# Two transformer blocks in one kernel: compressed weights ahead of index scores, last heads scaled ahead of modulation factors, another bank for transposes, a half tile split sooner

## The edit

Five moves in the lists of instructions and in the bank plan; no arithmetic is added. (1) VectorE makes the compressed attention's masked weights before the index scores, not after them. (2) After the 24 units VectorE scales the last heads first and makes `gain2` and `gg` afterwards; the copy of the reciprocals into `coef` goes, since the reciprocal is written there. (3) The fourth group of transposes `h3T` goes to bank 2, not to bank 0. (4) ScalarE makes the high parts of the second half tile of `out2` before `mixed_high(2)`. (5) The casts `iota16` and `iota4` move from the start of the second block's input product to the place ahead of `mixed_normed(0)`.

```diff
@@ psum_plan
-    transposed("h3T")
+    for q in range(4):
+        group(("h3T", q), H3_BANK[q])
+    turn[0] += 4
...
+H3_BANK = (5, 6, 7, 2)
@@ scalar
             mixed_high(1)
+            high_parts(("out2", 0, 1))
             mixed_high(2)
             high_parts(("out2", 1, 1))
@@ vector, compressed attention
+            for tb in range(TB):
+                link(ts(wsc[:, tb, :], plain[:, tb, PL_WI:PL_WI + 4], IDX_SCALE, None, ALU.mult))
             for g in range(2):
                 ps = wait_full(dve, ("Sc", g))
...
             tt(sv, sv, cmax.unsqueeze(2).to_broadcast([P, 16, N_CMP]), ALU.subtract).then_inc(s_sc, 1)
 
+            dve.wait_ge(s_pc, 1)
+            link(nc.vector.tensor_reduce(lsum[:, 0:16], sv, AX.X, ALU.add))
             for tb in range(TB):
-                link(ts(wsc[:, tb, :], plain[:, tb, PL_WI:PL_WI + 4], IDX_SCALE, None, ALU.mult))
+                hs = slice(tb * HEADS, (tb + 1) * HEADS)
+                ins = tt(sv[:, hs, :], sv[:, hs, :],
+                         per_block("cmp01")[:, tb, :].unsqueeze(1).to_broadcast([P, HEADS, N_CMP]), ALU.mult)
+            ins.then_inc(s_pcz, 1)
+
             for tb in range(TB):
                 width = (tb + 1) * P
                 wait_read(dve, ("L", 2 * tb))
...
-            dve.wait_ge(s_pc, 1)
-            link(nc.vector.tensor_reduce(lsum[:, 0:16], sv, AX.X, ALU.add))
-            for tb in range(TB):
-                hs = slice(tb * HEADS, (tb + 1) * HEADS)
-                ins = tt(sv[:, hs, :], sv[:, hs, :],
-                         per_block("cmp01")[:, tb, :].unsqueeze(1).to_broadcast([P, HEADS, N_CMP]), ALU.mult)
-            ins.then_inc(s_pcz, 1)
@@ vector, after the 24 units
-            link(stt(gain2, mod[:, 32:40], 1.0, vall("g_pre_ffn"), ALU.add, ALU.mult))
-            link(tt(gg[:, 0:8], mod[:, 16:24], vall("g_post_mix"), ALU.mult))
-            nc.vector.memset(coef[:, 0:1], 0.0).then_inc(s_ggf, 1)
-
-            coefficients("dsa", None)
+            a = KINDS["dsa"]
+            link(nc.vector.reciprocal(coef, lsum[:, a:a + 16]))
             for tb in range(TB):
                 weighted("dsa", ("O", "dsa", tb), tb, 512, False)
                 nc.vector.memset(stat[:, 153 + tb:154 + tb], 0.0).then_inc(s_o, 1)
             low_parts(("out", 0, 0))
+            link(stt(gain2, mod[:, 32:40], 1.0, vall("g_pre_ffn"), ALU.add, ALU.mult))
+            tt(gg[:, 0:8], mod[:, 16:24], vall("g_post_mix"), ALU.mult).then_inc(s_ggf, 1)
             features_low("oT", None)
@@ vector, input product of the second block
             nc.vector.memset(coef[:, 0:1], 0.0).then_inc(s_mksq, 1)
-            link(nc.vector.tensor_copy(iota16[:, :], iota[:, 0:TOPK]))
-            link(nc.vector.tensor_copy(iota4[:, :, :], iota[:, :].unsqueeze(2).to_broadcast([P, P, 4])))
             link(nc.vector.memset(hqe, 0.0))
@@ vector, ahead of the mixed heads' norm
+            link(nc.vector.tensor_copy(iota16[:, :], iota[:, 0:TOPK]))
+            link(nc.vector.tensor_copy(iota4[:, :, :], iota[:, :].unsqueeze(2).to_broadcast([P, P, 4])))
             mixed_normed(0, ("hgo",))
```

## What the kernel has to compute

```python
def first_block(x, c, positions, w_ada, ..., w_out, w_up, w_down):
    mod = c @ w_ada[l] + b_ada[l]
    sh1, sc1, gt1, sh2, sc2, gt2 = jnp.split(mod, 6, axis=-1)
    h = rms_norm(x, g_pre_mix[l]) * (1.0 + sc1[:, None]) + sh1[:, None]
    ... = jnp.split(h @ w_in[l], splits, axis=-1)
    # three-way attention: compressed keys, chosen blocks, window
    # and attention over keys that an index score picks
...
def nsa_attention(...):
    s_c = jnp.einsum('bgrtd,bngd->bgrtn', q_t, k_cmp) * scale
    p_c = masked_softmax(s_c, mask_c)
    o_cmp = jnp.einsum('bgrtn,bngd->bgrtd', p_c.astype(v_cmp.dtype), v_cmp)
...
def dsa_attention(...):
    logits = jnp.einsum('bqhd,bsd->bqhs', qib, k_idx).astype(jnp.float32)
    score = jnp.einsum('bqh,bqhs->bqs', wb.astype(jnp.float32) * idx_scale, jax.nn.relu(logits))
    _, sel = lax.top_k(score, k_top)
...
def second_block(x, mem, ...):
    h = rms_norm_2(x, norm_mix_gain[l])
    sb_q, sb_k, sb_v, hg_q, hg_f, hg_i, hg_g, mem_q = jnp.split(h @ w_in[l], ...)
    mixed = jnp.concatenate([sb_o, hg_o, mem_o], axis=-1)   # each normed per head
    x = x + mixed @ w_out[l]
    x = x + peer_ffn(rms_norm_2(x, norm_ffn_gain[l]), ...)  # 16384 experts, top 16 per head
```

## The kernel as it stood

| what | value |
|---|---|
| time, median of 3 runs | 1515.25 us (1513.32 to 1517.54) |
| the profiled execution | 1512.21 us, its span 1510.4 us |
| PE (TensorE matmul) busy | 1419.9 us, 94% |
| POOL (GpSimd) busy | 981.9 us, 65% |
| DVE (VectorE) busy | 873.0 us, 58% |
| ACT (ScalarE) busy | 745.1 us, 49% |
| mean granted TensorE clock | 0.97 of full |
| chain of work that ended last | PE 65%, DVE 16%, POOL 3% of the span |

### Profiler output for the unedited kernel

The page is one execution under the profiler, slowest core; times in us unless marked ns, Lnnn a source line. Parts: engine busy times, 40 slices in busy tenths (PEclk is TensorE's granted clock), DMA queues, the critical chain, the costliest instruction groups (busy, mean ns, idle before and its releaser), DMA issues.

```text
span 1510.4 us, 23097 instructions
## 1 busy us (share of the span) xinstructions
PE 1419.9 (94%) x9108; PEld 1230.4 (81%) x9108; DVE 873.0 (58%) x1501; ACT 745.1 (49%) x1368; POOL 981.9 (65%) x710
## 2 busy tenths in 40 slices
PE   5798998999998899899999999999999999999998
PEld 2676777799786897679998999899997888888886
DVE  5655773555524786621889939999894343322222
ACT  2442223666445657444554464455554555555554
POOL 0567624566764553145899998778886777766675
PEclk9896899999999999999999999999999999999999
DMA  9442223455654332034544555555656666555552
GB/s 382 150 167 112 112 112 140 167 172 190 253 197 165 140 118 106 28 112 170 206 171 156 175 186 184 179 181 179 203 182 218 234 248 244 208 185 182 192 195 84
DMA packets 48588, 263.78 MB, mean 175 GB/s; under 512 B 5472, under 2 KB 14048, under 8 KB 19040
## 3 DMA queue, kind: packets, MB, share of 16 engines
q1 hardware_dynamic: 38272, 251.68, 46.3%
q10 hardware_dynamic: 10208, 10.63, 2.0%
HBM read 252.84 MB, written 9.44 MB: 174 GB/s over the span
## 4 chain that ended last, share of the span: by engine, by line
PE 65%; DVE 16%; POOL 3%; issue 1%; ACT 1%; PEld 0%; PEldq 0%; DVEq 0%; ACTq 0%
PE bank L1381 24%; PE bank L788 22%; PE bank L752 16%; DVE arena L2613 4%; DVE hotg L2613 4%; DVE arena L2609 3%; POOL v_lo L1912 3%; DVE hots L2609 2%; PE bank L1161 1%; DVE arena L2625 1%; DVE arena L2495 1%; PE bank L769 0%; DVE hT_lo L1969 0%; PEld bank L788 0%; PE bank L1327 0%
## 5 line engine op out<-in xcount | busy, mean ns | idle before, releaser
L1912 POOL TENSOR_TENSOR v_lo<-ring,v_hi 128x512 fp32r<-128x512 f32 x448 | 620.3, 1402 | 168.9 <-ACT v_hi L1812 160.4
L1904 POOL TENSOR_TENSOR v_lo<-ring,d_hi 128x512 fp32r<-128x512 f32 x213 | 294.7, 1395 | 303.5 <-ACT d_hi L1503 238.1
L1812 ACT CAST v_hi<-ring 128x512 fp32r<-128x512 f32 x512 | 315.4, 621 | 307.7 <-PE bank L1381 164.3
L752 PE MATMUL bank<-hT_hi,v_hi 128*128 128x256 f32 x1024 | 294.8, 288 | 5.4 <-POOL v_lo L1912 5.3
L752 PE MATMUL bank<-hT_lo,v_hi 128*128 128x256 f32 x1024 | 286.3, 280 | 0.0
L752 PE MATMUL bank<-hT_hi,v_lo 128*128 128x256 f32 x1024 | 286.1, 279 | 0.0
L1503 ACT CAST d_hi<-ring 128x512 fp32r<-128x512 f32 x236 | 144.0, 621 | 172.3 <-PE bank L788 148.9
L1381 PE MATMUL bank<-v_hi,mix_hi 128*128 128x512 f32 x512 | 202.5, 396 | 3.2 <-DVE mix_lo L2640 3.2
L1381 PE MATMUL bank<-v_hi,mix_lo 128*128 128x512 f32 x512 | 201.9, 394 | 0.0
L1381 PE MATMUL bank<-v_lo,mix_hi 128*128 128x512 f32 x512 | 201.9, 394 | 0.0
L752 PEld LDWEIGHTS bank<-hT_hi,v_hi 128*128 128x128 f32 x1024 | 192.4, 188 | 7.1 <-POOL v_lo L1912 4.2
(11 more groups left out here) (329 smaller groups left out, 2437.5 us busy)
## 6 DMA issues: line engine op xcount, KB each, us to landing
ring<-w_dram SPq DMA_DIRECT2D x230, 1024.0 KB, 4.8
gate_dram<-gput ACTq DMA_DIRECT2D x64, 128.0 KB, 3.1
gget<-gate_dram SPq DMA_DIRECT2D x32, 256.0 KB, 5.0
x<-x_dram SPq DMA_DIRECT2D x1, 1024.0 KB, 5.5
arena<-mem_dram ACTq DMA_DIRECT2D x1, 1024.0 KB, 11.1
out_dram<-x SPq DMA_DIRECT2D x1, 1024.0 KB, 4.0
arena<-const_dram ACTq DMA_DIRECT2D x1, 884.0 KB, 9.3
arena<-vec_dram ACTq DMA_DIRECT2D x1, 144.0 KB, 4.5
```

What stands on the lines that cost most here:

```text
L752: return nc.tensor.matmul(out_, lhsT, rhs, start=start, stop=stop)
L1812: nc.scalar.copy(v_hi[:, r, :], quarter(at, r)).then_inc(s_vhi, 1)
L1904: nc.gpsimd.tensor_tensor(v_lo[:, r, :], dense_quarter(d, r), d_hi[:, r, :], ALU.subtract).then_inc(s_dpl, 1)
L1912: nc.gpsimd.tensor_tensor(v_lo[:, r, :], quarter(at, r), v_hi[:, r, :], ALU.subtract).then_inc(s_plo, 1)
```

## Expected

TensorE was taken to bound the whole span, but to idle at each change, behind waits through VectorE, ScalarE or GpSimd. Terms summed to 18.7 us, less 1 us kept back: 1497.5 us, between 1490 and 1507 us.

## On the chip

Faster: a run takes 1.2% less time than it did.

Over 20 runs each, the changed kernel took 1492.55 us (median; 1487.88 to 1506.74) and the kernel before 1513.41 us (1503.98 to 1519.74, but for one execution of 1769.71). Executions over 1.5% above the fastest of their kernel are left out of the ratios. The ratio is 0.9882, with a 95% interval from 0.9862 to 0.9903: 1.2% faster, or 17.9 us (1513.41 x 0.0118). The means without the one long execution, 1494.67 and 1512.95 us, say nearly the same (18.3 us). The profiled executions have spans of 1489.5 and 1510.4 us, 20.9 us apart.

What follows compares the result with a forecast made beforehand.

Steps and rivals of the forecast that it cites:

- half tile: Second half tile of the output product: TensorE's 3.69 us idle goes, about 13 slow matmuls behind it quicken; 5.5 us.
- Compressed weights: Compressed attention: masked weights made ahead of eight index operations are ready before TensorE's filler matmuls end; 4.7 us gained.
- Last heads: After the 24 units: scaling starts once the last unit's values end, about 231.3 us, two factors moved behind; 3.0 us.
- Bank and casts: Second block's input product: TensorE begins 2.9 us sooner, VectorE's list too, without the 1.52 us cast; 5.5 us with clock.
- One us kept back: Over the whole sum of 18.7 us: 1 us held back for contention and clock.
- The strongest way to slower: Gains lost in next waits; ScalarE's early split delays heads, slowing 59 output-product matmuls: 11 us, near 1525 us; slower: 0.02.

## Afterwards

### Why the prediction was right

The prediction was 1497.5 us for a kernel that had measured 1515.25 us before, a gain of 17.75 us, in a range from 1490 to 1507 us; the changed kernel took 1492.55 us. The ratio over 20 runs each, 0.9882, is a gain of 17.9 us; by the medians it is 20.9 us. The direction was right, and so was the mechanism in three of the four terms; in the fourth, the half tile, a step failed. That the sum came so near is in part luck, as errors of both signs cancelled.

The main cause of the gain: in four places TensorE stood idle because an instruction that it needed stood behind others in another engine's list, or because a bank was held, and the change took these waits away in series. The four stages got 4.85, 4.20, 6.40 and 2.81 us shorter, 18.26 us in all, and with its part alone put back each grew again: by 4.50, by 4.2, by 4.21 and 2.26 for bank and casts, and by 1.62 us, 16.8 us in all.

- *Compressed weights, 4.7 us.* TensorE would no longer wait for masked weights that VectorE made behind the index scores. Right. TensorE's idle time of 4.72 us went; the stage lost 4.85 us, and with this part alone put back it gained 4.50 us.
- *Last heads, 3.0 us.* The scaling of the last heads would start as soon as their values are there, with two small operations moved behind it. The mechanism was right: TensorE's wait fell by 3.1 us (4.59 to 1.49), and the two operations hide under the transposes. The size was too small, as this term had no clock in it: 4.20 us. The 16 transposes took 1.94 us and not 3.65, a gain of 1.7 us, and TensorE's next wait grew by 0.6 us. With the old order alone the kernel lost 4.2 us in the stage and 2.4 us in the products behind it; 1.5 of these 2.4 us may be a draw of the clock.
- *Bank and casts, 5.5 us.* TensorE would start a product 2.9 us sooner once the fourth group of transposes has another bank, and VectorE's list behind it would start as much sooner and lose a cast of 1.52 us. Right, a little low: 6.40 us. The start came 2.8 us sooner. With the old bank alone the stage took 4.21 us more, the lower clock behind the longer wait included. With the casts alone put back it took 2.26 us more: the sum had priced the longer of two casts. The reading that mattered was that TensorE's late start was passed on: VectorE waited 5.46 us for ScalarE's split, which waited for TensorE to give back a buffer, and VectorE's list then ended in the memory keys that held TensorE again.
- *Half tile, 5.5 us.* This is the step that failed: it measured 2.81 us. It said that TensorE's idle time of 3.69 us ahead of the second half tile was the wait for the split of the weights and would go whole, with some 13 slow matmuls behind it. Only 1.8 us of it went, and with the split alone put back the stage took 1.62 us more; about 1.0 us of the 2.81 was a draw of the clock. The profile names for a wait the releaser that came last, here GpSimd's low part of the weights. Another came 2.2 us before it: the low part of the second pair of heads, which VectorE makes only after a reciprocal of 3.35 us. The order of calls in VectorE's list showed it before any run. With 1.88 us of idle time left the clock fell again for eight matmuls. Moving that low part ahead of the reciprocal took another 2.28 us off this stage (15.69 to 13.41 us), and only then was this idle time gone and the clock kept, with 0.92 us of idle time further on; both moves together are worth 5.09 us there (18.50 to 13.41), near the 5.5 us expected of the first alone.
- *One us kept back.* The errors, 1.2 us too little for the heads, 0.9 for the bank and casts, and 2.7 too much for the half tile, nearly cancelled, so the sum is better than its terms.
- *The strongest way to slower*, gains lost in the next waits and an early split on ScalarE that delays the heads, did not happen. ScalarE's last early copy began at 614.40 us and ended at 615.02, and the high parts of the third pair followed at 615.06; VectorE had given them free at 615.03 us, so they waited for nothing worth naming. What the early split did cost is 0.28 us on VectorE, whose low part of the second pair of heads ran beside GpSimd's subtractions (0.76 to 0.77 us in the five traces with this order, 0.48 in the two without the early split).

What can't be credited to the change: in the first two profiles the 24 units of attention were 2.5 us shorter and the expert values 3.5 us longer than before. The traces of the six other kernels show both to be draws of the execution: five kernels with the changed kernel's instructions up to the end of the units took 83.1 to 104.7 us for them, and the expert values took 362.3 to 363.8 us in all six, against 367.13 in the changed kernel's own profile. The 1.29 us less between the half tile and the first expert score are a draw too: behind an idle time of 2.29 us there the clock fell in four of the eight traces, which took 70.4 to 71.0 us, and not in the four others, which took 69.1 to 69.4 us. Whether a shorter gap ahead of the units makes a good draw more likely was not settled: it would need the clock of many executions, and each kernel here left one trace. The 3.5 us of the expert values are spread evenly over 1536 matmuls: from the first hundred to the last they started 233.3 ns apart in that one profile and 231.1 ns in the seven others, with the granted clock at full in both. What made them 1% slower stays open.

### What to carry to other kernels

For each wait that you mean to remove, write down all that the waiting instruction needs and when each is ready, not only the releaser that the profile names; the gain ends at the second latest. In a list that keeps its order, put the part that another engine waits for ahead of long work that only later parts need, and put work that nobody waits for where the engine is idle. A gap on TensorE can cost more than its length, as the matmuls behind it may run at the lower level for a while: here they did behind every gap of 3.2 us or more, and behind gaps of 1.2 to 2.4 us in some places and executions and not in others. Count it, but as a spread. And where one part is worth less than the runs of one kernel differ by, compare stages between fixed instructions of the traces; here they agreed within 0.2 us where the totals spread by 19 us.

### What the runs showed of the hardware

- The spread of the changed kernel's runs goes along with the clock: the 20 executions from 1487.88 to 1506.74 us had mean granted clocks from 0.984 down to 0.969. Much of it can arise in one stage of many short matmuls, the 24 units, which took between 83.13 and 104.70 us with identical instructions. In the longest of these the granted clock stood at half, 1.2 GHz, for 30 us on end while TensorE shows as 98 to 99% busy.
- Behind a gap the number of slow matmuls varies. Behind the same gap of 3.7 us about 13 matmuls started 0.43 us apart in the kernel before and six in the kernel with the split put back; behind a gap of 1.86 to 1.90 us it was seven or eight in each of five traces. The Trainium skill, in "TensorE: Matmul & The Clock Gate", section "What's actually happening", says that the number of slow matmuls at the start of a kernel varies between its runs. The traces agree, for a gap in the midst of a kernel.
- Operations of VectorE on eight columns, with two inputs, took 1.24 to 1.29 and 1.18 us while GpSimd worked through its subtractions, and 0.17 us when it had just ended (GpSimd's last one ended at 227.56 us, the operation began at 227.62). The reciprocal, with one input, took 0.25 us in the midst of them. In the Trainium skill, "SBUF — State Buffer", section "SBUF: two separate sides", VectorE and GpSimd share a pair of ports that one of them holds for a whole instruction, and a VectorE operation with two inputs in SBUF needs it. By that rule such an operation, however small, can wait for a whole GpSimd instruction, 1.24 us here (3.71 / 3), and one with a single input, outside the modes that use two ports, need not; the trace agrees in both. The copy of 16 columns took 0.90 us in the same place and ended with GpSimd's third subtraction (227.17 and 227.14 us), which by the same section fits an operation in a mode that uses two ports.
- The cast of 512 columns took 1.52 us in the kernel before, where a cast of 16 columns took 0.17 us ahead of it; with the casts put back into the changed kernel the first took 1.30 us and the second 0.43; in the idle place to which the change moved them they took 0.17 and 0.43 us. The wait of about 1.1 us fell on the one that began just after a GpSimd instruction (492.79 after 492.72 us, and 496.13 after 496.11).
